# Context dots and sums dealt anew over the stages of a diffusion trunk, with one refinement moved from GpSimd to VectorE

## What was changed

Per layer the dots are dealt 8, 10, 70 and 40: first gate projection, second gate projection, recurrent part, convolution part. The sums are dealt 58, 38, 12 and 20: convolution part, q, k, v part, attention core, `attm`. The slots of some phases change, and with them how many gathers are issued ahead. The refinement of the second gate projection goes from GpSimd to VectorE. The modulation pieces of layer 0 stand at units 1 + 28 i / 12, rounded down, in place of every second unit.

```diff
-        MOD_UNITS = (1, BLOCKS - 1)
+        piece_units = [1 + i * (UNITS - BLOCKS) // PIECES for i in range(PIECES)]
...
-            h, u = where(n)
-            i = len(MOD_UNITS) * h + MOD_UNITS.index(u) if u in MOD_UNITS else PIECES
-            return i if i < PIECES else None
+            return piece_units.index(n) if n in piece_units else None
...
     def prepare(self, pool):
-        pool.wait_ge(self.S[0], 32)
+        if self.d == 0:
+            pool.wait_ge(self.S[0], 32)
+
+    def vector_first(self, dve, step):
+        if self.d:
+            dve.wait_ge(self.S[0], 32)
...
-        pool.wait_ge(step.sem, step.n)
+        if self.d == 0:
+            pool.wait_ge(step.sem, step.n)
+        else:
+            pool.wait_ge(self.dve_steps, 2 * (t + 1))
...
+    def pool_last(self, pool, step):
+        pool.wait_ge(self.S[5], 1)
...
+                refiner = "gpsimd" if d == 0 else "vector"
+
                 def refine(c):
+                    engine = nc.gpsimd if d == 0 else nc.vector
+
                     def after(step, m, half):
                         at = half_cols(c, half)
-                        step(nc.gpsimd.tensor_tensor(kk[:, m, at], kk[:, m, at], lb[1][:, at], ALU.mult))
-                        step.mark(nc.gpsimd.tensor_tensor(kk[:, m, at], kk[:, m, at], lb[0][:, at], ALU.add))
+                        step(engine.tensor_tensor(kk[:, m, at], kk[:, m, at], lb[1][:, at], ALU.mult))
+                        step.mark(engine.tensor_tensor(kk[:, m, at], kk[:, m, at], lb[0][:, at], ALU.add))
                     return after
...
-                jobs += [Job(w_in(T, l, first + c), h_split, False, "scalar", sig(c), "gpsimd", refine(c)) for c in range(2)]
+                jobs += [Job(w_in(T, l, first + c), h_split, False, "scalar", sig(c), refiner, refine(c)) for c in range(2)]
...
-DOTS = 16, 56, 56
-BEFORE = DOTS[0], DOTS[0] + DOTS[1]
-SUMS = {"conv": 38, "qkv": 38, "core": 12, "attm": 40}
-PHASES = (("u", DOTS[0], (1, 2)), ("u", DOTS[1], (0, 1, 2, 3, 4)), ("u", DOTS[2], (2, 3, 4)),
-          ("conv", SUMS["conv"], (0, 1)), ("qkv", SUMS["qkv"], (0, 1, 2, 3, 4)), ("core", SUMS["core"], (0, 1, 2, 3, 4)), ("attm", SUMS["attm"], (0, 1, 2)))
+DOTS = 8, 10, 70, 40
+BEFORE = list(itertools.accumulate(DOTS))
+SUMS = {"conv": 58, "qkv": 38, "core": 12, "attm": 20}
+PHASES = (("u", DOTS[0], (1, 2)), ("u", DOTS[1], (0, 1, 2)), ("u", DOTS[2], (3, 4, 0, 1, 2)), ("u", DOTS[3], (3, 4)),
+          ("conv", SUMS["conv"], (0, 1, 2)), ("qkv", SUMS["qkv"], (0, 1, 2, 3, 4)), ("core", SUMS["core"], (0, 1, 2, 3, 4)), ("attm", SUMS["attm"], (0, 1, 2)))
+AHEAD = 2
...
-class Shares(Behind):
+class SharesAndDots(Behind):
+
+    FIRST = 3
+    n_vector = n_pool = DOTS[1]
...
+    def vector(self, dve, j):
+        self.experts.dot(dve, BEFORE[0] + j)
+
     def pool_first(self, pool):
-        for j in range(BEFORE[0], BEFORE[0] + CTX_SLOTS):
+        for j in (*range(BEFORE[0], BEFORE[0] + self.FIRST), *range(BEFORE[1], BEFORE[1] + AHEAD)):
             self.experts.gather_u(pool, j)
+
+    def pool(self, pool, j):
+        if j + self.FIRST < DOTS[1]:
+            self.experts.gather_u(pool, BEFORE[0] + j + self.FIRST)
```

More of the change, by code:

```diff
@@ L199, in projections @@
             beside.tile_done, beside.low_done, beside.split_of = tile_done, low_done, lambda c: PIECES + 2 * c + 1
+            beside.dve_steps = dve_steps
             def all_empty(eng, r):
@@ L2287 @@
 PICKS = 16
-DOTS = 16, 56, 56
-BEFORE = DOTS[0], DOTS[0] + DOTS[1]
-SUMS = {"conv": 38, "qkv": 38, "core": 12, "attm": 40}
-PHASES = (("u", DOTS[0], (1, 2)), ("u", DOTS[1], (0, 1, 2, 3, 4)), ("u", DOTS[2], (2, 3, 4)),
-          ("conv", SUMS["conv"], (0, 1)), ("qkv", SUMS["qkv"], (0, 1, 2, 3, 4)), ("core", SUMS["core"], (0, 1, 2, 3, 4)), ("attm", SUMS["attm"], (0, 1, 2)))
-IN_CONV = [(kind, j) for at, kind, j in sorted([((j + 0.5) / DOTS[2], "u", j) for j in range(DOTS[2])]
+DOTS = 8, 10, 70, 40
[4 more added lines that the diff above has]
+AHEAD = 2
+IN_CONV = [(kind, j) for at, kind, j in sorted([((j + 0.5) / DOTS[3], "u", j) for j in range(DOTS[3])]
                                                + [((j + 0.5) / SUMS["conv"], "v", j) for j in range(SUMS["conv"])])]
@@ L2466 @@
 class ChoosingAndDots(Behind):
-    FIRST_HEAD, RUN = 1, 8
+    FIRST_HEAD, RUN = 1, 15
     n_vector = (PH - FIRST_HEAD) * PICKS + DOTS[0]
@@ L2524, in vector_at @@
         e, (rec, conv, qkv) = self.experts, self.windows
-        for j in dealt(DOTS[1], t, *rec):
-            e.dot(dve, BEFORE[0] + j)
+        for j in dealt(DOTS[2], t, *rec):
+            e.dot(dve, BEFORE[1] + j)
         for half, window in enumerate((conv, qkv)):
@@ L2532, in vector_at @@
             if kind == "u":
-                e.dot(dve, BEFORE[1] + n)
+                e.dot(dve, BEFORE[2] + n)
             else:
@@ L2540, in pool_all @@
         e = self.experts
-        for j in range(BEFORE[0] + CTX_SLOTS, BEFORE[1]):
+        for j in range(BEFORE[1] + AHEAD, BEFORE[2]):
             e.gather_u(pool, j)
@@ L2544, in pool_all @@
             if kind == "u":
-                e.gather_u(pool, BEFORE[1] + n)
+                e.gather_u(pool, BEFORE[2] + n)
             else:
@@ L3244, in trunk @@
                     context_out(nc, l, T, ident, bufs, kept, room, E)
-                recurrent_branch(nc, l, T, h_split, main, by_token(rooms[0]), by_token(rooms[1]), ring, ident, (ChoosingAndDots(E), Shares(E)), E.y)
+                recurrent_branch(nc, l, T, h_split, main, by_token(rooms[0]), by_token(rooms[1]), ring, ident, (ChoosingAndDots(E), SharesAndDots(E)), E.y)
                 mixer_middle(nc, l, T, h_split, rooms, by_token, by_channel, main, ring, ident, E)
```

## What the kernel has to compute

```python
def peer(h, wq, keys, u_tab, v_tab):          # 128 tokens at a time
    q = (xb @ wq).reshape(128, 8, 2, 128)
    s = einsum('thpd,hpnd->thpn', q, keys)
    s_top, i_top = top_k(s, 16)
    ...                                       # idx: 16 picks of each head
    g = softmax(best, axis=-1)
    ue, ve = u_tab[idx], v_tab[idx]           # rows of 1024 floats
    act = gelu(einsum('td,thkd->thk', xb, ue))
    return einsum('thk,thkd->td', g * act, ve)

def forget_log(fx, lb, shape):                # of each direction of the recurrence
    f = lb + (1.0 - lb) * sigmoid(fx)
    return log(f).reshape(shape)
```

## Baseline

| what | value |
|---|---|
| median of 3 runs | 6220.03 us |
| profiled execution, time and span | 6213.37 us, 6211.5 us |
| PE, DVE, ACT, POOL busy | 85%, 68%, 38%, 30% of the span |
| layer 0: second gate projection | about 730 to 785 us: PE 51.79, DVE 24.56, POOL 29.73 us busy |
| layer 0: `mid` | 907 to 1431 us |
| layer 0: attention core | 1431 to 1599 us: PE 142.42, DVE 114.04 us busy |
| layer 1: attention core | 4530 to 4654 us: PE 118.56, DVE 108.32 us busy |
| layer 0: `attm`, PE's waits for DVE | `h_low` 12.1, `room` 7.2, `att_out_low` 7.0, `attm_wl` 2.2 us |
| layer 0: granted clock | 1.00 in 1040 to 1431 us, 0.92 in 1599 to 1720 us, 0.87 in 1720 to 1790 us |

### One profiled run, no edit

One profiled execution on the slowest core, in us unless ns is written; L12 is line 12 of the kernel. 1 busy time (PEld: TensorE's weight loads), 2 busy tenths in 40 slices (PEclk: granted clock), 3 DMA queues, 4 the chain that ended last, 5 costly groups with the idle time before them and its releaser, 6 DMA issues. The chain is left out here.

```text
span 6211.5 us, 91045 instructions
## 1 busy us (share of the span) xinstructions
PE 5281.0 (85%) x33928; PEld 3626.9 (58%) x33928; DVE 4241.6 (68%) x8325; ACT 2379.5 (38%) x5537; POOL 1890.8 (30%) x1833
## 2 busy tenths in 40 slices
PE   7979889998968888888789798899998788888886
PEld 6759778787753333333267597777876533333332
DVE  3147767896787777777741477778987877777677
ACT  1123672223424444444421236722252344444444
POOL 0002424432233333333300023244313233333332
PEclk8989999999989999999999899999999999999999
DMA  8834117877569999999976431178726799999998
GB/s 342 337 145 143 68 47 271 296 256 260 202 234 421 421 421 421 420 418 417 419 289 256 160 131 64 55 278 303 254 99 244 299 421 421 421 421 420 418 417 351
DMA packets 296524, 1813.63 MB, mean 292 GB/s; under 512 B 35120, under 2 KB 58864, under 8 KB 141940
## 3 DMA queue, kind: packets, MB, share of 16 engines
q0 software_dynamic: 221184, 1342.28, 54.2%
q1 hardware_dynamic: 74902, 465.54, 19.6%
HBM read 1792.74 MB, written 17.04 MB: 291 GB/s over the span
## 5 line engine op out<-in xcount | busy, mean ns | idle before, releaser
L2165 PE MATMUL ex_ps_y<-ring,peer_small 128*128 128x512 f32 x1632 | 793.1, 614 | 203.9 <-ACT peer_small L2115 201.4
L2165 PE MATMUL ex_ps_y<-early,peer_small 128*128 128x512 f32 x1632 | 786.5, 610 | 196.8 <-ACT peer_small L2115 194.5
L2006 DVE CUSTOM_DVE_ANT_0 early<-early,ex_ps_h 128x1024 f32<-128x1024 f32 x408 | 497.8, 1220 | 295.2 <-DMA early<-in_peer_uv,ex_index 291.8
L2006 DVE CUSTOM_DVE_ANT_0 ring<-ring,ex_ps_h 128x1024 f32<-128x1024 f32 x408 | 497.7, 1220 | 287.9 <-DMA ring<-in_peer_uv,ex_index 284.9
L2107 ACT ACTIVATE ex_act<-ex_dot 128x1 f32<-128x1 f32 x1024 | 205.4, 201 | 1260.0 <-DVE ex_dot L2006 1258.9
L2165 PEld LDWEIGHTS ex_ps_y<-ring,peer_small 128*128 128x128 f32 x1632 | 286.4, 192 | 627.3 <-issue 627.1
L2165 PEld LDWEIGHTS ex_ps_y<-early,peer_small 128*128 128x128 f32 x1632 | 285.7, 191 | 617.7 <-issue 617.2
L1742 POOL DMA_INDIRECT early<-in_peer_uv,ex_index x408 | 397.2, 973 | 627.1 <-PE ex_ps_y L2165 560.7
L1742 POOL DMA_INDIRECT ring<-in_peer_uv,ex_index x408 | 387.0, 949 | 659.4 <-PE ex_ps_y L2165 603.5
L2427 POOL DMA_INDIRECT ctx_rows<-in_peer_uv,ctx_iu x256 | 314.4, 1228 | 815.0 <-DMA rec_bounds<-lb_rows 250.9
L2434 POOL DMA_INDIRECT ctx_rows<-in_peer_uv,ctx_iv x256 | 301.8, 1179 | 689.7 <-DVE ctx_y L2463 483.9
(11 more groups left out here) (544 smaller groups left out, 12497.1 us busy)
## 6 DMA issues: line engine op xcount, KB each, us to landing
ring<-in_w_in SPq DMA_DIRECT2D x75, 2048.0 KB, 8.9
ci_w<-in_w_in SPq DMA_DIRECT2D x35, 2048.0 KB, 9.6
ring<-in_w_branch SPq DMA_DIRECT2D x23, 2048.0 KB, 9.7
ring<-in_mod_w SPq DMA_DIRECT2D x22, 2048.0 KB, 9.1
room<-in_peer_wq SPq DMA_DIRECT2D x14, 1024.0 KB, 25.7
co_w<-in_w_out SPq DMA_DIRECT2D x4, 2048.0 KB, 13.7
ring<-in_peer_wq SPq DMA_DIRECT2D x4, 2048.0 KB, 13.1
co_w<-in_peer_wq SPq DMA_DIRECT2D x4, 2048.0 KB, 7.6
```

Source lines behind the costliest of these rows:

```text
L2006: V.tensor_tensor_reduce(out=row, in0=row, in1=ps_h[:], scale=1.0, scalar=0.0, op0=ALU.mult, op1=ALU.add, accum_out=dot[n % 2][:, s:s + 1] ...
L2165: last = nc.tensor.matmul(ps_y[n % 2][:, c:c + 512], diag[s % DIAGS], v_row[slot(n, s)][:, c:c + 512], start=s == 0, stop=s == TOPK - 1)
```

## A guess before measuring

TensorE was taken to set the pace in all stages touched, standing still for VectorE in attention's output stage. The terms -18 - 4 + 10 - 2 = -14 us gave 6206 us, 8 in 10 between 6178 and 6232.

## On the chip

Run time stayed within half a per cent, up by 0.45%.

The kernel after takes 6248.72 us (median of 5 runs, 6246.65 to 6260.34) against 6220.05 us beside it: ratio 1.0045, interval 1.0034 to 1.0056. It is slower, by 28.7 us. The profiled execution of after spans 6246.4 us, 34.9 us more than that of before.

What follows compares the result with a forecast made beforehand.

Steps and rivals of the forecast that it cites:

- I charge 5 us in each layer: Middle projections: fourteen more dots in the recurrent part and four items in the convolution's part cost 10 us in all.
- The work that I added up, 17 and 5 us: Middle projections: fourteen dots at 1226 ns each, 17 us, in the recurrent part; four items, 5 us, in the convolution's part.
- The recurrent part priced by VectorE's work: Recurrent part of the middle projections: fourteen more dots counted at 1226 ns each of VectorE, 17 us.
- 8 to 10 us back in each layer: Attention's output stage: taking out twenty sums per layer shortens TensorE's waits for VectorE, 18 us over both layers.
- a dependence that stays: Attention's output stage: part of TensorE's 12.1, 7.2 and 7.0 us waits is multiply, add, copy, subtract after the last product.
- about 4 us: Layer 0 modulation pieces: three of eleven gaps widen, so about 4 of 18.1 us spent on their weights goes.
- waits for nothing: Second gate projection: TensorE waits for nothing there, so ten dots and the refinement fit on VectorE.
- about 1 us in each layer: Second gate projection: the last tile's shorter refinement gains about 1 us in each layer.
- The strongest way to the other side: Recurrent part: bound by VectorE and late rows, costing 15 us per layer, for 6234 us; slower overall had chance 0.17.

## Afterwards

### Why the prediction was wrong

The prediction was 6206 us, in a range of 6178 to 6232 us, with a gain forecast; the time was 6248.72 us, a loss of 28.7 us. The main cause is in the middle projections, which take 30.1 and 37.9 us longer in the two layers. Dots and sums were added where VectorE had little room, and each needs 512 KB of gathered rows that are about 6 us on their way, in the kernel before as well. VectorE stands before late rows in its fixed order, the low halves of the next weights come late behind it, TensorE stops, and its mean clock drops. Shown: with the gathers of these stages left out and all of VectorE's work kept, the middle projections took 521.0 and 520.3 us in place of 552.3 and 557.3 us, and with gathers of an eighth of the width 524.7 and 523.7 us. The step that failed was the charge for this stage.

- **"I charge 5 us in each layer" for fourteen dots and four items more in the middle projections. Wrong, and the main miss.** Measured +30.1 and +37.9 us: 8.1 and 14.1 us in the recurrent part, 21.1 and 22.7 us in the convolution's part. The work that I added up, 17 and 5 us, was nearly right: 16.8 and 7.0 us measured. What I left out was that VectorE, already busy for 89% of the convolution's part and working in order, has no room to make up for a late row. In the convolution's part VectorE was busy for 196.81 of 220 us before and for 203.67 of 241 us after: 6.9 us more work, 14.1 us more idle time. TensorE's waits for the low halves went from 9.4 to 21.2 us there, and it was busy for 9.3 us more with nearly the same matmuls, at a mean clock of 0.96 in place of 1.00. I read no row of this part. The price is steep at its end: with 98 items (dots and sums) the part took 246.3 us in layer 0, with 92 items, in the old slots, 222.1 us, and with 78 items 219.4 us, against 225.2 us before with 94.
- **The recurrent part priced by VectorE's work. Wrong in kind.** It took 185.1 and 189.3 us after, against 177.0 and 175.2 us before. With the dots cut to 64 columns it still took 184.0 and 181.3 us; with the gathers left out 175.1 and 174.4 us. With 56 dots in place of 70 it took 176.3 and 174.8 us, though only two rows instead of five were fetched ahead. So it is the gathers of the added dots: with gathers of an eighth of the width and all 70 dots in full it took 176.6 and 175.6 us. The share of the DMA engines in use, 0.84 after and 0.75 before, does not explain it by itself, as the convolution's part of before had 0.85, and a gather took 6.1 us to land in both kernels. Nor is VectorE's wait for rows longer in both layers: 17.4 and 15.2 us before, 16.6 and 28.5 us after. How fourteen more gathers turn into 8 to 14 us stays open.
- **"8 to 10 us back in each layer" in attention's output stage. Right in direction, too small.** Measured 24.5 and 24.2 us. Of TensorE's three waits there, of which I took a good part for a dependence that stays, two thirds were VectorE's backlog: 12.1, 7.2 and 7.0 us fell to 2.8, 2.1 and 3.9 us. VectorE's wait for rows fell from 19.3 to 2.6 us, and the clock of the stage's start rose from 0.92 to 0.95. But this gain is no gain for the kernel: with the twenty sums put back and all else changed, it took 6245.63 us (ratio 1.0041) where the whole change gives 1.0045.
- **"about 4 us" from the spacing of the modulation pieces. Right, a little small.** The attention core of layer 0 went from 155.2 to 148.3 us; eleven waits for weights, 18.1 us, became eight, 12.5 us, one fewer for each widened gap. Layer 1, which has no pieces, moved by 0.7 us.
- **The second gate projection "waits for nothing" and gains "about 1 us in each layer". Wrong.** It lost 6.0 and 8.2 us. I priced VectorE's added work, which does fit, and overlooked that GpSimd, free of the refinement, also stopped waiting for the bounds. It issued the first of its five gathers 5.7 us earlier, among the loads of the scan's constants, which ScalarE copies before its first evacuation; that wait grew from 3.8 to 9.1 us, and TensorE then stood 4.3 us for ScalarE. With that one wait put back the stage took 48.1 and 48.0 us, and the kernel 6230.63 us (ratio 1.0008). Against 48.0 and 48.1 us before, the gain of 1 us did not come either.
- **"The strongest way to the other side", late rows and VectorE in the recurrent part, 15 us in each layer.** Late rows were the right suspect, and in the recurrent part the price was near, 8.1 and 14.1 us. But the mechanism reached the convolution's part too, where it cost more, and that I did not foresee. The 6234 us named for it do not follow from the sum either: 15 us in each layer in place of 5 us give 6226 us.

In sum the stages give +68.0 for the middle projections, +14.2 for the second gate projection, -7.6 for the attention core and -48.7 us for attention's output stage. With the gathers behind the bounds, 56 dots and 38 sums in place of 70 and 58, and the spacing kept, the kernel took 6215.36 us beside 6225.64 us (ratio 0.9982, 0.9973 to 0.9992). Not settled is what of the 6 us comes of sharing the DMA engines with the weights' loads and what of the gathers' own bytes; leaving out or narrowing the gathers takes both away. Each of these two kernels, and the one with narrow dots and sums, was run once; the differences in the middle projections, 27.6 us or more in each layer, are far above the 7.0 us by which two kernels with the same program in the middle projections differed there.

### What to carry to other kernels

Before work that needs its own transfers is moved into another stage, read that stage's own row: the engine's busy share and its waits for transfers. Here an in-order engine at 89%, fed by rows that take 6 us, turned late rows into stops of the engine behind it, and 7 us of added work cost 21 us. When a change takes an engine off a job, look at which waits go with it: a wait that nobody needs for data may be what keeps bulk transfers behind the small ones that start the stage. A wait that looks like a chain of dependent steps can be mostly backlog of the engine waited for, and then shrinks when work is taken away; look where the removed work then stands.

### What the runs showed of the hardware

- Five gathers of 512 KB, the first of them issued 5.7 us earlier, delayed the scan's constants (64 to 256 KB each) on another queue, and ScalarE behind them, by 5.3 us; a load of 2 MB of weights on that queue took 15.7 us in place of 10.7 us. The Trainium skill, in "DMA: Bandwidth & Descriptors", "Queues, rings and completion order", says that each DMA engine takes turns between the queues that it has work for, a packet at a time; the trace agrees, in that packets of both queues start in every microsecond from 751 to 759 us, and ScalarE had the constants at 759.2 us, after three of the five gathers had landed and before the other two.
- A gather of 512 KB landed 5.7 to 6.3 us after its issue (medians) beside the weights' loads in the convolution's part, and 5.9 to 6.4 us in the kernel before; one of 64 KB, with the same 128 rows, after 2.8 to 2.9 us. The same page of the Trainium skill, in "Anatomy of one DMA — SWDGE (gpsimd) path", gives a fixed part of about 2.0 us and a part by bytes; the estimate by its fit is 3.2 and 2.2 us, so the narrow one agrees within a microsecond and the wide one, on a loaded machine, takes nearly twice as long.
- Either remedy alone, no late rows or hardly any work, brought the middle projections to 519 to 521 us, but by different parts: without gathers the recurrent part took 175.1 us and the convolution's part 221.9 us in layer 0, with narrow dots and sums 184.0 and 214.5 us. Without gathers TensorE was busy for 206.97 of 217 us in the convolution's part, with VectorE at 93%, and waited 10.0 us for the low halves, against 9.4 us before with VectorE at 89%: more work cost nothing there as long as nothing was late.
